# Forgetting attention in two passes: a maximum first, forget sums as extra rows of the keys, exponentials over two banks, row sums from ones beside the values

**Trace summary.** The page is one execution under the profiler, slowest core; times in us unless marked ns, Lnnn a source line. Parts: engine busy times, 40 slices in busy tenths (PEclk is TensorE's granted clock), DMA queues, the critical chain, the costliest instruction groups (busy, mean ns, idle before and its releaser), DMA issues.

```text
span 3285.3 us, 45022 instructions; the slowest of 8 cores (3268.0 to 3285.3 us)
## 1 busy us (share of the span) xinstructions
PE 2881.5 (88%) x15708; PEld 1528.8 (47%) x15742; DVE 1291.5 (39%) x2208; ACT 856.8 (26%) x1679; POOL 125.6 (4%) x247
## 2 busy tenths in 40 slices
PE   5999998978777776999998999997668957999996
PEld 2555554444333332555554555553334523555553
DVE  3323426723434535233325233325561036233325
ACT  3110112014464464110113110113703353110112
POOL 0000000000000000000000000000000000000000
PEclk9999999978797796999999999998979978999997
DMA  6322131440101000321220321222011000321213
GB/s 150 49 46 35 28 52 5 42 99 20 24 10 33 14 20 1 53 42 20 49 46 7 55 39 20 49 36 37 15 21 28 1 0 1 55 40 20 49 26 104
DMA packets 55287, 118.22 MB, mean 36 GB/s; under 512 B 9728, under 2 KB 24960, under 8 KB 55072
## 3 DMA queue, kind: packets, MB, share of 16 engines
q0 software_dynamic: 33408, 88.11, 17.1%
q1 hardware_dynamic: 21664, 27.22, 2.7%
HBM read 186.26 MB, written 17.14 MB: 62 GB/s over the span
## 4 chain that ended last, share of the span: by engine, by line
PE 79%; DVE 7%; ACT 6%; issue 5%; DMA 2%; SPq 1%; ACTq 0%; DVEq 0%; POOL 0%; POOLq 0%
PE ps L363 79%; ACT arena L774 3%; DVE arena L894 2%; DVE xT L951 2%; SPq L1274 1%; DMA vv<-arena 1%; DMA xT<-xT_in 0%; DMA poolA<-owa 0%; DVE arena L1101 0%; DVE arena L1092 0%; DVE arena L900 0%; ACT arena L703 0%; DVE arena L1124 0%; ACT arena L706 0%; DMA yT<-arena 0%
## 5 line engine op out<-in xcount | busy, mean ns | idle before, releaser
L363 PE MATMUL ps<-arena,poolA 128*128 128x416 bf16 (+1 forms) x8320 | 1473.7, 340 | 42.6 <-ACT arena L786 33.0
L363 PEld LDWEIGHTS ps<-arena,poolA 128*128 128x128 bf16 x8320 | 816.7, 98 | 696.5 <-issue 68.7
L363 PE MATMUL ps<-arena,poolB 128*128 128x416 bf16 (+1 forms) x4160 | 825.5, 353 | 130.2 <-DVE xT L951 70.7
L363 PEld LDWEIGHTS ps<-arena,poolB 128*128 128x128 bf16 x4160 | 410.3, 100 | 538.6 <-issue 261.7
L932 DVE TENSOR_TENSOR arena<-ps,arena 128x416 bf16<-128x416 f32 (+1 forms) x440 | 258.7, 588 | 952.7 <-PE ps L363 952.6
L722 ACT ACTIVATE arena<-ps 128x416 bf16<-128x416 f32 (+1 forms) x440 | 226.2, 514 | 1435.1 <-PE ps L363 1435.0
L921 DVE SCALAR_TENSOR_TENSOR xT<-ps,xT 128x416 f32<-128x416 f32 (+1 forms) x640 | 374.1, 588 | 241.6 <-PE ps L363 241.6
L363 PE MATMUL ps<-arena 128*128 128x416 bf16 (+6 forms) x1612 | 346.8, 310 | 90.8 <-ACT arena L774 75.3
L363 PEld LDWEIGHTS ps<-arena 128*128 128x128 bf16 x1628 | 155.5, 99 | 267.7 <-issue 183.1
L363 PE MATMUL ps<-arena,ones_b 128*128 128x512 bf16 (+4 forms) x728 | 214.0, 336 | 56.6 <-ACT arena L696 47.2
L774 ACT ACTIVATE arena<-ps,arena 128x512 bf16<-128x512 f32 (+5 forms) x456 | 228.4, 518 | 117.3 <-PE ps L363 114.0
(11 more groups left out here) (107 smaller groups left out, 733.6 us busy)
## 6 DMA issues: line engine op xcount, KB each, us to landing
poolA<-wgu POOLq DMA_DIRECT2D x88, 512.0 KB, 5.3
poolB<-wd POOLq DMA_DIRECT2D x88, 256.0 KB, 9.5
xT<-xT_in SPq DMA_DIRECT2D x32, 208.0 KB, 12.0
yT<-arena SPq DMA_DIRECT2D x32, 208.0 KB, 2.0
poolA<-ewa POOLq DMA_DIRECT2D x10, 512.0 KB, 10.1
vv<-arena SPq DMA_DIRECT2D x16, 256.0 KB, 2.0
kT<-arena SPq DMA_DIRECT2D x16, 208.0 KB, 2.0
poolA<-owa POOLq DMA_DIRECT2D x6, 512.0 KB, 10.5
```

Of the source, the lines that this page charges most:

```text
L363: return pe.matmul(out, lhsT=lhsT, rhs=rhs, start=start, stop=stop, skip_group_check=True)
```

**Timings so far.**

| what | before |
|---|---|
| time, median of three runs | 3286.03 us |
| profiled execution, its own time | 3286.84 us |
| its span (slowest core) | 3285.3 us |
| spans of the 8 cores | 3268.0 to 3285.3 us |
| TensorE / VectorE / ScalarE busy | 2881.5 / 1291.5 / 856.8 us |
| chain that ended last | TensorE 79%, VectorE 7%, ScalarE 6%, issue 5%, DMA 2% |
| one exponential, 128 partitions by 512, 384, 256, 128, 16 columns | 686, 579, 473, 367, 273 ns |
| one copy on ScalarE from PSUM, 128x512 / 128x416 | 597 / 517 ns |
| three exponentials of 128x512 in a row start at | 845.00, 845.93, 846.85 us |

**Computes.**

```python
def fox_block(q, c_q, q_pos, k, v, c_k):
    s = jnp.einsum('bqhd,bkhd->bhqk', q, k, preferred_element_type=jnp.float32) * (HD_B ** -0.5)
    s = s + jnp.transpose(c_q, (0, 2, 1))[:, :, :, None] - jnp.transpose(c_k, (0, 2, 1))[:, :, None, :]
    mask = jnp.arange(k.shape[1])[None, :] <= q_pos[:, None]
    s = jnp.where(mask[None, None], s, -jnp.inf)
    p = jax.nn.softmax(s, axis=-1).astype(v.dtype)
    return jnp.einsum('bhqk,bkhd->bqhd', p, v)

# even_mixer
z = h @ w_in
xa, gb, gc, q, k, v, fl = jnp.split(z, E_SPLITS, axis=-1)
ca, new_sconv = causal_dwconv(gc * xa, sconv_ctx, conv_w)
ya = gb * ca
logf = jax.nn.log_sigmoid(fl + b_f)
c = jnp.cumsum(logf, axis=1)          # the sample: over the cached logf and its own
y = jnp.concatenate([ya, yb], axis=-1) @ w_out      # yb: the attention
```

**Patch.** Every score block is computed twice. The first pass has queries on the partitions: per head 40 blocks of up to 512 keys for the prompt and 5 for the sample, each reduced by VectorE to a row maximum. The negated maxima are transposed by one matmul and go by DMA into row 67 of the query tile. The second pass has keys on the partitions and contracts 68 rows: 64 of the head, three bf16 pieces of -8 times the cumulative sum beside the keys (against ones), and the negated maximum beside the queries (against ones). So the exponential needs no bias, and one instruction covers up to 1024 columns in two PSUM banks. The value tile carries 64 columns of ones between its two heads, so that one matmul gives values and row sums; the matmul with ones is gone, and the reciprocal is Ln and Exp on ScalarE instead of VectorE's reciprocal. The forget logits and cumulative sums are computed during the convolution, with heads on partitions and a scan on VectorE, and pass through a DRAM buffer. The four pair projections of 40 jobs become two (two matmuls each), the first one inside heads 4 and 5. One list gives the order of TensorE, ScalarE and VectorE: the queries and keys of the next pair, the maxima of the next head, half of the values and that projection stand between the steps.

```diff
+def attn_steps():
+    steps = []
+    for Q in range(4):
+        for j in range(0, 4 * Q, 2):
+            steps.append((Q, [(j, 0, 0, 512), (j + 1, 512, 0, 512)]))
+        steps.append((Q, [(4 * Q, 0, 0, 512), (4 * Q + 1, 512, 128, 384)]))
+        steps.append((Q, [(4 * Q + 2, 0, 256, 256), (4 * Q + 3, 256, 384, 128)]))
+    steps.append((4, [(j, 16 * j, 0, NS) for j in range(17)]))
+    return steps
+def max_units(h):
+    return [("p1", h, qt, ch) for qt in range(16) for ch in range(qt // 4 + 1)] + [("p1s", h, ch, 0) for ch in range(5)] + [("mfin", h, 0, 0)]
+def qk_units(p):
+    return [(m, p, t, 0) for t in range(5) for m in ("pq", "pk")]
+def spread(units, n):
+    return [units[len(units) * i // n:len(units) * (i + 1) // n] for i in range(n)]
+def attn_order():
+    order = qk_units(0)
+    runs = spread(max_units(0), 17)
+    for j in range(17):
+        order.append(("v", j, 0, 0))
+        order.extend(runs[j])
+    order.append(("mtr", 0, 0, 0))
+    out_units = [("po", c, t, 0) for c in range(DC) for t in range(5)]
+    order.append(("qk", 0, 0, 0))
+    for h in range(8):
+        fill = []
+        if h % 2 == 1 and h < 7:
+            fill += qk_units(h // 2 + 1)
+        rest = max_units(h + 1) if h < 7 else []
+        more = [("v", j, 1, 0) for j in range(17)] if h == 2 else out_units[20 * (h - 4):20 * (h - 3)] if h in (4, 5) else []
+        if more:
+            mixed = spread(rest, len(more))
+            rest = [u for one, run in zip(more, mixed) for u in [one] + run]
+        runs = spread(fill + rest, 15) + [[] for _ in range(NSTEP - 15)]
+        if h < 7:
+            runs[18] = [("mtr", h + 1, 0, 0)]
+        for st in range(NSTEP):
+            if st + 1 < NSTEP:
+                order.append(("qk", h, st + 1, 0))
+            elif h < 7:
+                order.append(("qk", h + 1, 0, 0))
+            order.extend(runs[st])
+            order.append(("pv", h, st, 0))
+    return order
...
 # TensorE
-                    ins = mm(PS[ob][:, n0_:nq], v_ap, pT[si % 2][:nk, 0:N], idx == 0, idx == nkt - 1)
-                    if idx == nkt - 1:
-                        ins.then_inc(*sig(f"ps{ob}", "o", pr, gi))
-                    ins = mm(PS[ob + 1][:, n0_:nq], ones_b[:nk, :], pT[si % 2][:nk, 0:N], idx == 0, idx == nkt - 1)
...
+                    elif kind == "p1":
+                        n_w += 1
+                        q, kk = Qa[i % 3][0:67], Ka[i % 3][0:67]
+                        if j == 0:
+                            pe.wait_ge(*of("k1", i // 2, 4))
+                            pe.wait_ge(*of("c in", i))
+                            pe.wait_ge(*of("cs in", i))
+                        take(wb, ("mx", i, j, k))
+                        full = 512 if k < j // 4 else 128 * (j % 4)
+                        qj = q[:, j * 128:(j + 1) * 128]
+                        if full:
+                            ins = mm(PS[wb][:, 0:full], qj, kk[:, k * 512:k * 512 + full], True, True)
+                        if k == j // 4:
+                            mm(PS[wb][:, full:full + 128], maskneg[:], ident_b[:], True, False)
+                            ins = mm(PS[wb][:, full:full + 128], qj, kk[:, j * 128:(j + 1) * 128], False, True)
+                        ins.then_inc(*sig(f"ps{wb}", "p1", i, j, k))
...
+                    elif kind == "pv":
...
+                        pe.wait_ge(*of("pT", h, s))
+                        for kt, col, n0, w in tiles:
...
+                            ins = mm(PS[ob][:, n0:n0 + w], lhs, pT[g % 2][0:nk, col:col + w],
+                                     kt == 0, ends_block(s) and kt == tiles[-1][0])
...
 # ScalarE
-                        act.activation(out=pT[si % 2][:nk, 0:N], in_=PS[b][:nk, 0:N], func=AF.Exp, bias=b_ap,
-                                       scale=0.125).then_inc(*sig("pT", "pT", pr, si))
+                        act.activation(out=pT[sbuf][:, 0:w], in_=PS2[sbuf][:, 0:w], func=AF.Exp, scale=0.125).then_inc(
+                            *sig("pT", "pT", h, s))
...
+                        act.activation(out=rl[o_rows, :n], in_=PS[ob][l_rows, :n], func=AF.Ln).then_inc(*sig("rl", "rll", h, Q))
+                        act.wait_ge(*of("rll", h, Q))
+                        act.activation(out=rl[o_rows, :n], in_=rl[o_rows, :n], func=AF.Exp, scale=-1.0).then_inc(
+                            *sig("rl", "rl", h, Q))
...
 # VectorE
-                        dve.reciprocal(out=rl[rows, 0:nq], in_=PS[ob + 1][rows, 0:nq]).then_inc(*sig("rl", "rl", pr, gi))
+                        dve.tensor_reduce(out=mp[:, j, k:k + 1], in_=PS[wb][:, :w], axis=mybir.AxisListType.X, op=ALU.max).then_inc(
+                            *sig("mx", "mx", i, j, k))
...
+                        elif (cc, t) in ((1, 2), (2, 3)):
...
+                            dve.tensor_tensor_scan(out=lfa[:, :n], data0=ones_f[0:8, 0:1].to_broadcast([8, n]), data1=lfz[:, :n],
+                                                   initial=0.0, op0=ALU.mult, op1=ALU.add).then_inc(*sig("lfd", "scan", w))
```

More of the change, by code:

```diff
@@ L285, in build_program @@
         place = {}
-        held = {"A": [], "B": []}
+        held = {}
+        next_slot = {"A": 0, "B": 0}
         for ring, name in items:
[L288 to L292, removed]
+            slot = EVEN_SLOT.get(name)
+            if slot is None:
+                slot = next_slot[ring]
+                next_slot[ring] = (slot + 1) % (NA if ring == "A" else NB)
+            elif name == ("ewo", 7):
+                next_slot[ring] = 2
+            place[name] = (ring, slot, held.get((ring, slot)))
+            held[(ring, slot)] = name
         def wA(name):
@@ L310, in w_source @@
             if kind == "ewv":
-                return ewv_in[:, rest[0], :], 520
+                return ewv_in[rest[0]], 1024
+            if kind == "ewl":
+                return ewl_in, 64
             if kind == "owv":
@@ L316, in w_source, with pv_key @@
             return owo_in[rest[0] * 128:(rest[0] + 1) * 128, :], 1024
[L318 to L349, removed]
+        order = attn_order()
+        def pv_key(h, s):
+            return ("o", h, STEPS[s][0]) if ends_block(s) else ("pv", h, s)
         def prog_pe(pe):
@@ new lines, in even_attn @@
+                n_w = 0
+                for kind, i, j, k in order:
+                    wb = 6 + n_w % 2
+                    if kind in ("pq", "pk", "p1", "p1s", "mtr", "po") or (kind == "v" and j == 1):
+                        n_w += 1
+                    if kind in ("pq", "pk"):
+                        t0, n = TT[j]
+                        act.wait_ge(*of(kind, i, j))
+                        dst, name = (Qa, "q") if kind == "pq" else (Ka, "k")
+                        for hh in range(2):
+                            h = 2 * i + hh
+                            if h >= 3:
+                                act.wait_ge(*of("s", h - 3, NSTEP - 1))
+                            act.activation(out=dst[h % 3][0:64, t0:t0 + n], in_=PS[wb][64 * hh:64 * hh + 64, :n],
+                                           func=AF.Copy).then_inc(*sig("qk", f"{name}{hh}", i, j))
+                    elif kind == "v":
+                        n = TK[i][1]
+                        vb = (i + j) % 2
+                        act.wait_ge(*of("pval", i, j))
+                        if i >= 2:
+                            act.wait_ge(*of("v out", i - 2, j))
+                        else:
+                            act.wait_ge(*of("k out", 3 + 5 * j))
+                            act.wait_ge(*of("k out", 4 + 5 * j))
+                        act.activation(out=vst[vb][:n, 0:256], in_=PS[2 * (i % 2) if j == 0 else wb][:n, 0:256], func=AF.Copy).then_inc(
+                            *sig("vst", "vst", i, j))
+                    elif kind == "qk":
+                        h, s = i, j
+                        Q, tiles = STEPS[s]
+                        sbuf = n_g % 2
+                        act.wait_ge(*of("s", h, s))
+                        if n_g >= 2:
+                            act.wait_ge(*of(*pv_key((n_g - 2) // NSTEP, (n_g - 2) % NSTEP)))
+                        n_g += 1
+                        w = tiles[-1][1] + tiles[-1][3]
+                        if Q == 4:
+                            act.activation(out=pT[sbuf][0:16, 256:272], in_=PS2[sbuf][0:16, 256:272], func=AF.Exp,
+                                           scale=0.125).then_inc(*sig("pT", "pTs", h, s))
+                            w = 256
+                        act.activation(out=pT[sbuf][:, 0:w], in_=PS2[sbuf][:, 0:w], func=AF.Exp, scale=0.125).then_inc(
+                            *sig("pT", "pT", h, s))
+                    elif kind == "pv" and ends_block(j):
+                        h, Q = i, STEPS[j][0]
+                        n = 512 if Q < 4 else NS
+                        ob = 4 + (5 * h + Q) % 2
+                        o_rows = slice(64 * (h % 2), 64 * (h % 2) + 64)
+                        l_rows = slice(64 - 64 * (h % 2), 128 - 64 * (h % 2))
```

(151 more changed lines are left out.)

542 lines of the change are left out of this document (262 added, 280 removed).

**Forecast.** VectorE, then ScalarE in the last six steps, bounds each head: 375 us for eight, prologue 60, tail 60, so 495 for 645, 150 less; convolution adds some 14. Forecast 3150 us, 3090 to 3220 8 times in 10.

**Outcome.** Run time went up by 3.6%.

The changed kernel takes 3404.4 us (median of 3403.1, 3404.4 and 3408.3) against 3285.2 before: a ratio of 1.0365, with a 95% interval of 1.0345 to 1.0386. In some runs of several kernels of this study one die ran at a lower clock than the other and the time was up to 13% longer; all comparisons here leave those runs out.

The account below looks back on a forecast made before the run.

Parts of the forecast that it names:

- prologue: Layer 0 before the heads: projections, values, maxima of head 0 and memsets, put at about 60 us.
- eight heads: Layer 0's attention: heads of 43 us plain, 50 to 60 with other work between, 25 for the last, summed to 375 us.
- last projection with its norm: The tail of layer 0's attention, put at 60 us, as before.
- convolution: Forget gates in the convolution: some 14 us for 40 more matmuls and VectorE passes over 2064 columns on 8 partitions.
- The prices of single instructions: In the heads: a reduction of 512 columns at 692 ns, priced by the cast; a two-bank exponential at about 1.1 us.
- VectorE sets the pace of the 15 steps with fill and ScalarE that of the last six: Within a head: VectorE needs 35 us with handovers, ScalarE about 30, the last six steps about 8; 43 us for a plain head.
- TensorE was left out of the sum: In the heads: first-pass columns were to equal those of the removed ones matmuls; the head times came from VectorE and ScalarE.
- The rival that the forecast put last: In-order queues chain three engines, so times add: 70 us per head, prologue 80, 3340 us; slower had chance 0.07.
- the removals: In layer 0: the 43 us of cumulative sums, ones matmuls and 107.4 us of reciprocals go, the projection's adds halve.

**Why the prediction was wrong.**

The forecast was 3150 us, 135 faster. The change made the kernel 119 us slower, 3404.4 us, for one main cause: the first pass, which computes every score once more and reduces it. With the first pass cut to the diagonal blocks and nothing else changed, the kernel took 3161 us (two runs, 3156.1 and 3165.1), 244 us less. Of these, 172 stay when TensorE's clock is high: with the score matmuls filled up to 127 or 128 rows, the same cut brought 3313.7 down to 3141.8 us. The other 72 are clock that the first pass costs at 67 or 68 rows.

Against the forecast the stages came out so: prologue 97 us for 60, eight heads 575 for 375 (787 to 1362 us), last projection with its norm 65 for 60, convolution 25 for 14. That is the whole miss of 254 us to within 1, and 200 of it are the heads. With the rows filled and the clock high, the eight heads took 487 us (786 to 1273): so 88 of the 200 are the clock, and 112 are left for the sum of the engines' times.

- **The prices of single instructions were right.** A reduction of 512 columns was put at 692 ns and took 688; an exponential over 1024 columns at 1.1 us and took 1.02.
- **"VectorE sets the pace of the 15 steps with fill and ScalarE that of the last six" failed.** The forecast took the longer of these two engines and let everything else run beside it, so that a plain head cost 43 us. It took 63 in the changed kernel, and 53 with the rows filled and a clock of 0.84 (head 6, which has only the maxima of head 7 between its steps). In those 53 us TensorE is busy for 37.13, VectorE for 28.93 and ScalarE for 23.10: no engine is full. The chain of waits through them has 27.8 us of TensorE, 9.8 of VectorE, 5.6 of ScalarE, 1.7 of the DMA of the maxima and 7.2 of hand-overs (its shares, times 53). It goes from a reduction to TensorE and back, since the first pass has two banks and its matmuls stand in one fixed order with the second pass; at each block's end VectorE's multiply stands behind Ln and Exp, with the reductions behind it. The price of the reductions alone doesn't tell adding from overlapping: with the maximum over every fourth column that head got shorter by 9 us (53 to 44), and the forecast's rule allows up to 13 (from VectorE's 43 to ScalarE's 30). With the first pass cut and the rows filled the head took 29 us, where the forecast had 30 for ScalarE alone.
- **TensorE was left out of the sum.** The forecast gave no time to TensorE: it counted the columns of the first pass as those of the matmuls with ones that went (by the loops some 21,500 a head against 17,700) and its clock as no worse. The clock was 0.65 in heads 1 to 7 against 0.85 in the pairs before, and in that plain head, at 0.54, TensorE was busy for 50.88 of 63 us. With the numbers unchanged and rows of zeros added to the queries, the clock was 0.92 and the kernel 91 us faster. The kernel before lost 84 us, from 3288.9 to 3372.5, when its score matmuls went from 128 rows to 64. So the rows of the contraction lower the clock, and the kernel before had its high clock with rows of zeros that added nothing to its results. Short waits for the reductions were not the main reason: with the rows filled these waits grew from 64.2 to 86.1 us and the clock rose all the same, and with the reductions at a quarter of their columns head 6 still ran at 0.56.
- **The rows and the first pass work together.** With the first pass whole, 128 rows instead of 68 gain 91 us; with it cut, 19, and the clock at 68 rows is 0.84 instead of 0.65. Why the clock falls so much less without the first pass stays open. The share of matmuls over few rows doesn't explain it: it was one in three in the kernel before with 64 rows, whose clock was lower (0.68 to 0.78 by the core) than with one in two here.
- **The rival that the forecast put last was the right one, its number in part by luck.** It had the times add instead of overlapping, at 70 us per head, 80 us of prologue and 3340 us in all; it came to 72 (575 us for eight), 97 and 3404.4. But it said nothing of the clock. At the high clock adding gave 61 us per head (487 for eight) and 3313.7 us.
- **What the removals bring by themselves was not measured.** They are exponentials over two banks, ones beside the values, no reciprocals on VectorE, no cumulative sums between the stages and half of the projection's adds. With the first pass on the diagonal alone the kernel took 125 us less than before, and 144 less (0.9561 of before) with the rows filled too; both still carry the slower prologue and convolution.
- **The prologue and the convolution were mis-sized.** In the prologue TensorE waits 13.7 us behind nine memsets, of which six write four partitions at 1.78 us each. The maxima of head 0 cost more: with the first pass cut the prologue took 69 us instead of 97. Its clock of 0.68 was not what cost: at 0.85, with 6.8 us more of that wait, it still took 96. In the convolution TensorE waits some 15 us more. Passes over 2064 columns on 8 partitions (4.4 us for one scan on VectorE, 1.92 for one copy on ScalarE) stand in the queues of the engines that drain its banks, and ScalarE stood for 14.7 us behind the write of the cumulative sums to DRAM; with 40 more matmuls that is 25 us for the forecast's 14.

**What to carry to other kernels.**

When work is interleaved in one fixed order over three engines with two banks between them, sum the chain of one step through every engine instead of taking the longest engine; an engine busy for half of the time can still be what costs. Here rows of zeros in a contraction cost TensorE no time, and leaving them out cost the clock, so compare the granted clock in stretches with and without them before "cleaning them up". A second pass over all scores has to be weighed against what the maximum is needed for: here all of it but the diagonal blocks cost 172 us at a high clock and 244 as it was, more than the 144 and 125 us that the rest of the change gained.

**What the runs showed of the hardware.**

- Score matmuls over 64 to 68 of 128 rows went with a lower granted clock than the same matmuls over 127 or 128 in the same order: 0.65 against 0.92, 0.68 against 0.85, and 0.84 against 0.93, in three pairs of kernels. One such matmul, 16 queries against 512 keys at a clock of 0.50, took 0.60 us over 67 rows and over 127.
- The busy share of TensorE as the profile counts it doesn't tell which clock it got: 50.88 us busy of 63 went with 0.54, 37.13 of 53 with 0.84, though a part of the longer busy time is the low clock's own doing (a score matmul of 512 columns has a mean of 575 ns in the one kernel and 408 in the other). The Trainium skill ("TensorE: Matmul & The Clock Gate", Part 1) has the gate set by how busy TensorE has been recently. Read with this busy share, that rule gives the first stretch the higher clock; it had the lower one, and the measurement decides.
- A memset of 2064 columns of bf16 took 1.78 us on VectorE over 3, 4 and 64 partitions, one of 128 partitions by 1088 columns 0.96 us: the time followed the columns, not the partitions.
